# Position embeddings of the compression as two extra columns of a core's own tokens

### What does this kernel compute?

```python
def _compress(rows, w1, b1, w2, b2, pe):
    n, L = rows.shape[:2]
    n_sub = L // CMP_STRIDE                       # CMP_STRIDE = 16
    sub = rows[:, :n_sub * CMP_STRIDE].reshape(n, n_sub, CMP_STRIDE, NSA_KV_HEADS, HEAD_DIM)
    first = jnp.einsum('nspgd,pdh->nsgh', sub, w1[:CMP_STRIDE])
    second = jnp.einsum('nspgd,pdh->nsgh', sub, w1[CMP_STRIDE:])
    hid = first[:, :-1] + second[:, 1:] + (jnp.einsum('pd,pdh->h', pe, w1) + b1)
    return jnp.einsum('ncgh,hd->ncgd', jax.nn.gelu(hid), w2) + b2
...
    kc, vc = _compress_kv(kc_rows, vc_rows, p)    # once for the prompt, once for the sample's pages
```

### Which lines change?

The position embeddings are laid beside the own tokens as two more columns of `dein` and `own`: column 0 holds those of the first 16 positions, column 65 those of the last 16. The products with the own tokens run over 64 columns of each group in place of 63, shifted by one between the two halves of the weights, so that output column 0 holds the first half's embeddings times its weights, column 64 the second half's, and columns 1 to 63 the blocks. The 64 small products, the copy of their result and the products with ones are gone. The embeddings come by one DMA in place of two, VectorE copies them into `dein` before the tokens and waits for the constants there, and `hb` is two additions in place of one operation. `hid` moves to another place in `work`, and the pages' results begin at column 130 in place of 126.

```diff
-S_HID = 2 * NCMP
+S_HID = 130
...
-        pe_t = piece(32).rearrange("p (v n) -> p v n", v=2)
+        pe_t = piece(64).rearrange("p (v r q h) -> p v r q h", v=2, r=2, q=8)
...
-        dein = [work[:, 1024 * v:1024 * (v + 1)].rearrange("p (r q c) -> p r q c", r=2, q=8) for v in range(2)]
-        own = [work[:, 2048 + 1024 * v:3072 + 1024 * v].rearrange("p (g q c) -> p g q c", g=2, q=8) for v in range(2)]
-        hid = [work[:, 4096 + 252 * v:4096 + 252 * (v + 1)] for v in range(2)]
+        dein = [work[:, 1056 * v:1056 * (v + 1)].rearrange("p (r q c) -> p r q c", r=2, q=8) for v in range(2)]
+        own = [work[:, 1056 * (2 + v):1056 * (3 + v)].rearrange("p (g q c) -> p g q c", g=2, q=8) for v in range(2)]
+        hid = [work[:, 1152 + 252 * v:1152 + 252 * (v + 1)] for v in range(2)]
...
@@ TensorE
-                        nc.tensor.matmul(bank[6 + v][:, 0:2 * NCMP], w1[v][q // 8][:, q % 8, :], own[v][:, :, q % 8, q // 8:q // 8 + NCMP], start=q == 0, stop=q == 15)
-                pe.wait_ge(v_act, 3)
-                for v in range(2):
-                    for q in range(16):
-                        rows = slice(32 * (q % 4), 32 * (q % 4) + 32)
-                        last = nc.tensor.matmul(bank[1][rows, P * v:P * (v + 1)], pe_t[:, v, q:q + 1].to_broadcast([P, 32]), w1[v][q // 8][:, q % 8, :],
-                                                start=q < 4, stop=q >= 12)
-                last.then_inc(pe_made, 1)
+                        h = q // 8
+                        to = bank[6 + v][:, 0:130].rearrange("p (g x) -> p g x", g=2)[:, :, h:h + 64]
+                        nc.tensor.matmul(to, w1[v][h][:, q % 8, :], own[v][:, :, q % 8, 2 * h:2 * h + 64], start=q == 0, stop=q == 15, skip_group_check=True)
                 pe.wait_ge(pages_came, 16 * NPAGE)
...
-                        nc.tensor.matmul(to, w1[v][q // 8][:, q % 8, :], cmp_pages[v][:, :, q % 8], start=q == 0, stop=q == 15, skip_group_check=True)
-
-                    pe.wait_ge(pe_summed, 1)
-                    nc.tensor.matmul(bank[6 + v][:, 300:301], pe_sum[v], ones[:, 0:1], start=True, stop=True).then_inc(ring.used, 2)
+                        last = nc.tensor.matmul(to, w1[v][q // 8][:, q % 8, :], cmp_pages[v][:, :, q % 8], start=q == 0, stop=q == 15, skip_group_check=True)
+                    last.then_inc(ring.used, 2)
...
@@ VectorE
+                dve.wait_ge(consts_came, 16 * len(consts))
                 for v in range(2):
                     dve.wait_ge(fm_taken, 7 + v)
+                    copy(dein[v][:, :, :, 0:66:65], pe_t[:, v])
                     rows = FM[:, v, 0:SEQ].rearrange("p (c q r) -> p r q c", q=8, r=2)
                     for r in range(2):
-                        last = copy(dein[v][:, r], rows[:, r])
+                        last = copy(dein[v][:, r, :, 1:65], rows[:, r])
                     last.then_inc(split_made, 1)
...
-                dve.wait_ge(pe_made, 1)
-                copy(rms[:, 0:2 * P], bank[1][:, 0:2 * P]).then_inc(pe_summed, 1)
-
                 for v in range(2):
                     done(at["cmp"] + 2 * v + 1)
-                    ts(hb[:, v:v + 1], bank[6 + v][:, 300:301], 1.0 / 32, b1[:, v:v + 1], ALU.mult, ALU.add).then_inc(hb_made, 1)
+                    link(tt(hb[:, v:v + 1], bank[6 + v][:, 0:1], b1[:, v:v + 1], ALU.add))
+                    tt(hb[:, v:v + 1], bank[6 + v][:, 64:65], hb[:, v:v + 1], ALU.add).then_inc(hb_made, 1)
...
@@ ScalarE
-                    go(hid[v][:, 0:2 * NCMP], bank[6 + v][:, 0:2 * NCMP], ACT.Gelu_apprx_tanh, bias=hb[:, v:v + 1])
+                    of = bank[6 + v][:, 0:130].rearrange("p (g c) -> p g c", g=2)[:, :, 1:64]
+                    go(hid[v][:, 0:2 * NCMP].rearrange("p (g c) -> p g c", g=2), of, ACT.Gelu_apprx_tanh, bias=hb[:, v:v + 1])
```

More of the change, by code:

```diff
@@ L253, in program @@
         small_diag = biases[:TS + HALO, H * NEAR + SEQ:H * NEAR + SEQ + TS + HALO]
-        dein = [work[:, 1024 * v:1024 * (v + 1)].rearrange("p (r q c) -> p r q c", r=2, q=8) for v in range(2)]
-        own = [work[:, 2048 + 1024 * v:3072 + 1024 * v].rearrange("p (g q c) -> p g q c", g=2, q=8) for v in range(2)]
-        hid = [work[:, 4096 + 252 * v:4096 + 252 * (v + 1)] for v in range(2)]
+        dein = [work[:, 1056 * v:1056 * (v + 1)].rearrange("p (r q c) -> p r q c", r=2, q=8) for v in range(2)]
+        own = [work[:, 1056 * (2 + v):1056 * (3 + v)].rearrange("p (g q c) -> p g q c", g=2, q=8) for v in range(2)]
+        hid = [work[:, 1152 + 252 * v:1152 + 252 * (v + 1)] for v in range(2)]
         SCs = work[:SR, 0:C_END]
         PTs = work[:, C_END:C_END + 17 * SR].rearrange("p (b n) -> p b n", b=17)
-        pe_sum = [rms[:, P * v:P * (v + 1)] for v in range(2)]
         PC, PCT = work[:SS, 2700:2700 + NCMP], work[:NCMP, 2800:2800 + SS]
@@ L313, in program @@
         v_done, v_act, v_dve, v_ready, masked, u_made = (S(n) for n in ("v_done", "v_act", "v_dve", "v_ready", "masked", "u_made"))
-        split_made, hb_made, hid_made, cmp_done, cmp_taken, pe_summed = (S(n) for n in ("split_made", "hb_made", "hid_made", "cmp_done", "cmp_taken", "pe_summed"))
+        split_made, hb_made, hid_made, cmp_done, cmp_taken = (S(n) for n in ("split_made", "hb_made", "hid_made", "cmp_done", "cmp_taken"))
         mixed, mix_added, qbd_made = (S(n) for n in ("mixed", "mix_added", "qbd_made"))
@@ L334, in program @@
         x_high_d, sq_half = S("x_high_by_dve"), S("squares_half")
-        k_high, k_low, pe_made = S("keys_high"), S("keys_low"), S("pe_made")
+        k_high, k_low = S("keys_high"), S("keys_low")
         mem_high, mem_low = S("mem_high"), S("mem_low")
@@ L341, in program @@
                   (small_valid[:SR], I["small_valid"]), (halo_flag, I["halo_flag"].to_broadcast([P, 1])), (w2[:, 0], I["w_cmp2"][0]), (w2[:, 1], I["w_cmp2"][1]),
-                  (pe_t[:, 0], I["pe_cmp"][0]), (pe_t[:, 1], I["pe_cmp"][1]), (b1, I["b_cmp1"]), (b2k, I["b2k"]),
+                  (pe_t, I["pe_cmp"]), (b1, I["b_cmp1"]), (b2k, I["b2k"]),
                   (b2v, I["b2v"].to_broadcast([P, KV])), (ovl[:NCMP], I["overlap"]), (gm[:SS], I["gmat"]), (jj[:SS], I["jidx"]),
@@ L1890 @@
         "w_cmp2": np.stack([x[f"w_cmp2_{c}"][0] for c in "kv"]),
-        "pe_cmp": np.stack([x[f"pe_cmp_{c}"][0].reshape(16, P).T for c in "kv"]),
+        "pe_cmp": np.tile(np.stack([x[f"pe_cmp_{c}"][0].reshape(2, 8, 2, HD).transpose(3, 2, 1, 0) for c in "kv"], 1), (2, 1, 1, 1, 1)),
         "b_cmp1": np.stack([x[f"b_cmp1_{c}"][0] for c in "kv"], 1),
```

### What does the profiler show before the change?

How to read it: one execution, slowest core, us unless ns; L and a number is a source line. 1 busy time by engine, 2 the same in 40 slices (tenths; PEclk the granted TensorE clock), 3 DMA queues, 4 the chain that set the end, 5 groups by cost and what they waited for, 6 DMA issues and landing times.

```text
span 433.8 us, 8528 instructions; the slowest of 8 cores (429.8 to 433.8 us)
## 1 busy us (share of the span) xinstructions
PE 420.3 (97%) x3539; PEld 392.7 (91%) x3539; DVE 220.5 (51%) x579; ACT 133.4 (31%) x280; POOL 40.0 (9%) x61
## 2 busy tenths in 40 slices
PE   8999999999998899999999999999999999999994
PEld 8899999999994587889999978899999999999993
DVE  1994965654857787446341354323533333333334
ACT  3437120028715576652123443200200000000012
POOL 0103000049010000390000000000000000000000
PEclk9999999999998999999999999979999999999998
DMA  7996946879973000008979755628688888888821
GB/s 197 313 315 73 273 103 158 262 220 277 262 242 108 2 2 2 4 2 284 316 230 280 221 178 190 222 71 274 199 295 290 293 288 293 283 286 280 296 85 51
DMA packets 26686, 86.95 MB, mean 200 GB/s; under 512 B 5005, under 2 KB 6873, under 8 KB 25736
## 3 DMA queue, kind: packets, MB, share of 16 engines
q1 hardware_dynamic: 23048, 74.81, 54.3%
q0 software_dynamic: 2480, 10.49, 8.9%
q10 hardware_dynamic: 1120, 1.11, 0.9%
HBM read 82.23 MB, written 3.64 MB: 198 GB/s over the span
## 4 chain that ended last, share of the span: by engine, by line
PE 91%; DVE 5%; issue 2%; ACT 1%; POOL 0%; DVEq 0%; POOLq 0%
PE ps L1045 19%; PE ps L538 12%; PE ps L567 10%; PE ps L1053 9%; PE ps L660 6%; PE ps L1005 5%; PE ps L949 5%; PE ps L804 3%; PE ps L544 2%; PE ps L813 2%; PE ps L714 2%; PE ps L700 2%; PE ps L622 2%; PE ps L1026 2%; PE ps L774 1%
## 5 line engine op out<-in xcount | busy, mean ns | idle before, releaser
L1045 PE MATMUL ps<-from_compression,weight_ring 128*128 128x134 f32 x704 | 84.3, 277 | 0.4 <-issue 0.4
L1045 PEld LDWEIGHTS ps<-from_compression,weight_ring 128*128 128x128 f32 x704 | 82.3, 189 | 0.6 <-issue 0.6
L1074 DVE TENSOR_TENSOR weights_low<-weight_ring,weights_high 128x1024 fp32r<-128x1024 f32 (+2 forms) x23 | 27.3, 1185 | 49.1 <-ACT weights_high L1569 46.9
L1053 PE MATMUL ps<-biases,weight_ring 128*128 128x134 f32 x352 | 43.6, 277 | 0.0
L1569 ACT ACTIVATE weights_high<-weight_ring 128x1024 fp32r<-128x1024 f32 (+2 forms) x25 | 25.6, 1028 | 56.1 <-PE ps L660 25.7
L1053 PEld LDWEIGHTS ps<-biases,weight_ring 128*128 128x128 f32 x352 | 41.7, 190 | 0.0
L1795 ACT ACTIVATE values<-values,small 128x134 f32<-128x134 f32 x22 | 9.0, 407 | 103.0 <-DVE values L1525 103.0
L1517 DVE TENSOR_TENSOR values<-ps,root 128x134 f32<-128x134 f32 x22 | 6.5, 298 | 53.3 <-PE ps L1045 53.2
L538 PE MATMUL ps<-from_compression,weight_ring 128*128 128x134 f32 x256 | 30.0, 278 | 0.0
L538 PEld LDWEIGHTS ps<-from_compression,weight_ring 128*128 128x128 f32 x256 | 29.7, 189 | 0.2 <-DVE from_compression L1442 0.2
L567 PE MATMUL ps<-tokens_high,weights_low 128*128 128x388 f32 (+2 forms) x80 | 22.4, 322 | 0.0
(11 more groups left out here) (355 smaller groups left out, 859.3 us busy)
## 6 DMA issues: line engine op xcount, KB each, us to landing
weight_ring<-in_w_up SPq DMA_DIRECT2D x22, 512.0 KB, 5.4
weight_ring<-in_w_gate SPq DMA_DIRECT2D x22, 512.0 KB, 5.3
weight_ring<-in_w_down SPq DMA_DIRECT2D x22, 512.0 KB, 5.5
weight_ring<-in_w_fm SPq DMA_DIRECT2D x12, 512.0 KB, 10.4
weight_ring<-in_w_mk SPq DMA_DIRECT2D x8, 512.0 KB, 9.9
weight_ring<-in_w_o SPq DMA_DIRECT2D x8, 512.0 KB, 7.0
weight_ring<-in_w_xq SPq DMA_DIRECT2D x8, 512.0 KB, 5.4
weight_ring<-in_w_mv SPq DMA_DIRECT2D x8, 512.0 KB, 5.2
```

What stands on the lines that cost most here:

```text
L1045: last = nc.tensor.matmul(bank[2 * s + j % 2][:, 0:NQ], w[:, k, :], HN[:, k, :], start=k == 0, stop=k == KD - 1)
L1053: last = nc.tensor.matmul(bank[4 + o // 2][:, NQ * (o % 2):NQ * (o % 2 + 1)], w[:, 0, P * o:P * (o + 1)], ACTS[(j - 1) % 3], start=j == 1 ...
L1074: tt(to, ring.at(i), high, ALU.subtract).then_inc(w_low_v, 1)
```

### How fast was the old version?

| what | before |
|---|---|
| time, median of 3 runs | 434.34 us (434.33 to 436.93) |
| the profiled execution's own time | 435.63 us |
| its span, slowest of 8 cores (core 1) | 433.8 us (429.8 to 433.8) |
| TensorE busy (matmul) | 420.3 us, 97% |
| VectorE busy | 220.5 us, 51% |
| ScalarE busy | 133.4 us, 31% |
| GpSimd busy | 40.0 us, 9% |
| share of TensorE in the chain that ended last | 91% |
| moved by DMA | 86.95 MB, mean 200 GB/s |

### Faster or slower?

Run time went down by 0.52%.

| what | before | after |
|---|---|---|
| time, median of 18 runs each | 435.12 us (lowest 434.20) | 432.87 us (lowest 431.69) |
| ratio after / before | | 0.9948, 95% interval 0.9934 to 0.9961 |
| the profiled execution's own time | 435.63 us | 433.05 us |
| its span, slowest core | 433.8 us (core 1) | 430.9 us (core 0) |
| first own product to first score, every core | 16.95 us (two cores 16.94) | 14.53 us |

A forecast was written before the change was run, and what follows sets the result against it. TensorE was taken to bound the kernel from 112 to 129 us: 2.12 us leave, 0.16 us come in, net 1.96 us, so 434.34 - 1.96 = 432.4 us, 0.45% less. The range was 431.4 to 434.0 us.

The forecast's parts named there:

- The step that TensorE bounds this stretch and its saving moves everything behind it: From 112 to 129 us the chain of waits stays on TensorE; whatever leaves, net 1.96 us, moves everything behind forward.
- The step that nothing else takes the freed place: VectorE's extra copy falls before 4.38 us idle; the scores keep most of their 1.13 us margin over the bias work.
- The rival that the last stage's weights would not come earlier and the gain be lost there: In the last stage TensorE waits for weights, losing the gain: end at 434.3 us; no separate chance given.
- The term for the two extra columns: In the 64 own-token products on TensorE, 128 columns in place of 126 add 2.5 ns each, 0.16 us.
- 1.88 and 2 x 0.12 us: Small embedding products (1.88 us) and two summing steps (0.12 us each) leave TensorE before the scores, 2.12 us in all.

### Why was the prediction right, and where two of its terms were off?

The main cause: between the first product with the own tokens and the first attention score TensorE is busy without a break, and there the 32 small products of the embeddings (64 records in the trace, 1.88 us) are gone, together with the two products with ones that summed their rows (0.24 us) and two restarts, the lengthening of the page products behind the small products and behind the first sum (0.20 and 0.11 us). That stretch fell from 16.95 to 14.53 us on each of the eight cores, by 2.42 us, and the kernel by 2.25 us, from 435.12 to 432.87 (ratio 0.9948, 0.9934 to 0.9961). Forecast were 432.4 us from a start of 434.34, a saving of 1.96 us. That the time itself came within 0.5 us is in part luck: the kernel before took 0.78 us more over 18 runs than over the 3 that the forecast started from, and the larger saving made up for some of it.

The step that TensorE bounds this stretch and its saving moves everything behind it: right. With the small products put back alone the stretch was 16.60 us, with the round trip over VectorE and the sums alone 14.87, against 14.53 without either; 2.07 and 0.34 us add up to the whole. With the small products put in four times over, the scores began about 8 us later than in the changed kernel and the cores ended about 8 us later: from the first score to the end a core at a mean clock of 0.984 took 304.4 to 304.8 us, and one at 0.995 whose clock fell in the same stretches took 301.3 to 301.5 us, in the kernel before, in the changed one and in that one. With only one of the two parts put back it was 304.4 and 304.5 us at 0.984.

The step that nothing else takes the freed place: right. VectorE's copies of the embeddings fall into idle time, of which 4.19 us are left; the two additions of the bias end early enough that the split queries are ready 0.75 us before the scores, against 1.13 us in the kernel before.

The rival that the last stage's weights would not come earlier and the gain be lost there: it did not happen. From 290 us to the end TensorE was busy for 95% of the time before and after (137.05 of 143.8 and 133.92 of 140.9 us on the slowest cores).

The term for the two extra columns, 0.16 us, was mis-sized: they cost nothing. 64 own-token records took 7.38 us with 126 columns and 7.38 us with 128. The forecast had taken the price from 3.77 us for 32 page records against 7.38 for 64 own-token records, but the 3.77 us held the restart of 0.20 us; without the small products ahead, 32 page records took 3.57 us, 111.6 ns each. Between 126 and 128 columns the moving columns thus did not set the pace. With 134 columns, in the float32 records that run just ahead of the stretch, the records came a little further apart: 48 of them took 5.67 us, the last one 0.28 us long, so (5.67 - 0.28) / 47 = 114.7 ns. The Trainium skill, "TensorE: Matmul & The Clock Gate", sections "Back-to-back issue gap" and "LDWEIGHTS", says that load and product together set the spacing and that a load takes about its columns / 1.2 ns; the estimate by that page for 128 columns is 106.7 ns, near the 111.6 ns between records. The loads' own records do not fit that figure: they were 186 to 192 ns long with 128 columns, and 105 to 110 ns with 32, where it gives 27 ns. What sets the pace is therefore not shown.

The restarts were missing from the other side of the sum. The forecast subtracted 1.88 and 2 x 0.12 us, the groups' own lengths, and not the 0.20 and 0.11 us by which they lengthened the page products behind them. The zero for the columns and the 0.31 us of restarts are the whole of the miss, up to rounding: 2.42 us on the trace against 1.96 in the sum.

What stays open: the timed comparisons of the kernels with one part put back were too wide (intervals of 0.9 and 1.7%) to show 0.1 to 0.5% in the time itself; how the saving divides rests on the traces. Why the page products start later behind the small ones and behind a sum was not tried.

### What carries over to other kernels?

When a group of products leaves a busy TensorE, count what its coming and going did to its neighbours too: compare the neighbours' length per record with that of a long undisturbed run of the same shape. A constant added after a linear layer can ride along as extra columns of an operand that is streamed anyway; here two columns more, 128 in place of 126, cost nothing that the trace shows. With cores whose granted clocks change places from one execution to the next, compare the stretch in which the change acts, and the time from its end to the end of the core, on cores whose clock fell in the same stretches, rather than two spans.

### What did the runs show of the hardware?

The small products were cheap for their number: records of 0.273 us each, 64 of them in 1.88 us, so about 64 x 0.273 / 1.88 = 9 in flight at a time, as far as the records' ends can be trusted, which the profile models. They start in fours, and four take 4 x 1.88 / 64 = 0.12 us, about as long as one record with 128 stationary columns (0.112 us). The Trainium skill, "TensorEngine Tiling (Array Packing)", section "Key Properties", says that different tiles can load and multiply in parallel; the four groups of 32 columns here agree.

With 256 such records in a row, in the kernel with the small products put in four times, TensorE stopped after 129 of them on every core, for 0.07 to 2.06 us depending on the core, and waited for nothing that the profile shows. Core 5 of that kernel, waits of TensorE, 105 to 140 us (total, times, longest):

```profile
PE ps L707 <- issue: 2.1, 1, 2.1
```

On this core the granted clock then was 0.50 from 126 to 128 us, the 1.2 GHz level, and the 127 records behind the stop took 5.36 us in place of 3.70; on the other seven it was 1.00 from 105 to 136 us. Why TensorE stopped was not tried. The Trainium skill, "Runtime: NRT & Kernel Launch", section "Instruction fetch mechanics", says that an engine's instructions are refilled in blocks of 256; 129 records and their 129 weight loads are 258 instructions if each record is one, but no run here shows that the gap is such a refill.
